# Dividing by the softmax sums after the values product instead of before it, in one layer of a hybrid sparse-attention and convolution encoder

## The chip, the cores and the metric

The kernel runs on one core of a Trainium2 chip. The metric is the device time of one execution in microseconds (us). The time of a version is the median of several executions. Engines are named as in the profile: PE (TensorE, matmuls; PEld is its weight loads), DVE (VectorE), ACT (ScalarE), POOL (GpSimd), SP (SyncE, which issues most of the DMAs).

## The reference, cut to what matters

One layer over 1024 prompt tokens and 8 running streams of 16 tokens each, each with 1024 cached frames. Every query attends to the keys that an indexer selected; in the kernel the selection is an additive mask, so attention is dense over the admissible keys with the unselected ones at -1e30. The part that the change touches:

```python
logits = jnp.einsum('bqhd,bqkhd->bqhk', q, k_sel).astype(jnp.float32) * (HEAD_DIM ** -0.5)
logits = logits + jnp.moveaxis(bias, -1, 2)
logits = jnp.where(valid[:, :, None, :], logits, NEG)
p = jax.nn.softmax(logits, axis=-1).astype(vals.dtype)
return jnp.einsum('bqhk,bqkhd->bqhd', p, v_sel)
```

Around it stand RMSNorms, the projection, the indexer with its top-k, a causal depthwise convolution with a LayerNorm and swish, the output projections with gates, and a SwiGLU feed-forward block. All data are 32-bit floats.

## The kernel before, in words

The program is written engine by engine: each engine has its own in-order queue, and the order in it is the order of the Python code. Engines meet at named semaphores (`S("...")`), which count finished instructions. `Chain.link` adds an instruction and waits for it on the same engine.

The stage in question runs from about 644 to 867 us of the span, between the projections and the product with `w_attn_out` and `w_conv_out` (`branches`). It is a software pipeline over `steps`: 32 prompt pairs and 8 samples. A pair is one query block b (128 queries, keys 0 to (b+1)*128) and two heads; the blocks come in the order 7, 0, 6, 1, 5, 2, 4, 3, four times. A unit is one head of a pair. Samples stand before the pairs 10, 13, 16, 19, 22, 25, 27 and 29. Every engine runs the same loop over i, from 0 to `len(steps) + 5`, and each does its own share in it:

- PE: `logits` of step i (L1063) into banks 0 to 3; `turn_p` transposes the probabilities of the second head of step i-2 into banks 4 and 5 (L1086); `weighted` (L1105) multiplies the values of step i-3 with the turned probabilities of both heads into bank 7, columns 0 to 127, head e in partitions 64e to 64e+63; `turn_p` for the first head of step i-1. A sample has `logits_s` (L1076), a `turn_p` of nine blocks, of which the ninth goes to bank 7 (L1092), `weighted_s` (L1120) and `turn_out` (L1127). `layer_sums` (L1046) of the convolution's layer norm stand at the loop's end for some i.
- DVE: `biased` (L1902) adds bias and mask to the logits of both heads of step i and keeps the row minimum of the negated sums; then `normalize` of the second head of step i-1 and of the first head of step i. `normalize` waits for the exponential, takes the reciprocal of the row sum (L1898) and multiplies the head's probabilities by it in SBUF, up to 128x1024 (L1899). Then `diagonal`, `scaled` (the sample's own division, after its product, L1945 and L1948), `less_mean` (L1883) and `over_std` (reciprocals L1889 for i = 8, products L1891 for i = 9), and for i = `len(steps)` `conv_low`, which forms the low halves of the convolution's result (L1699, three pieces) and, as its last line, of the first merge weights (`wab_low(0, 0, True)`).
- ACT: `turned_p` of the second head of step i-2 copies the turned probabilities from banks 4 and 5 to `pT` (L1505; L1507 for the sample's ninth block); `exps` (L1495) of the first head of step i, with the row sum; `attended` (L1513) copies bank 7 of step i-3 to `attnT`; `turned_p` of the first head of step i-1; `exps` of the second head of step i. `swish` (L1484) for i = 10 to 13 and `layer_norm` change ACT's function table. At the end ACT makes the high halves (L1547), and behind the loop those of the merge weights (L1554) and of `attnT` (L1563).
- POOL: masks and near-diagonal biases (L2392, L2396, L2401).

`weighted` waits until all earlier pairs are out of bank 7 (`attn_made`), and so does the ninth block of a sample's `turn_p`. The first `branches` products (L831 and the two lines after it) wait for the low half of the first weights. In the trace a float32 matmul of ordinary kind has two records, a transpose one.

Of the kernel before, what the change touches and what calls it, by code (L numbers as in the profile page):

```python
# [38 lines left out]
P = 128  # L39
# [87 lines left out]
def build(nc, A, O):  # L127
    with ExitStack() as ctx:
# [149 lines left out]
        cT = uT[:, :, 0:NTOK]  # L278
        NLOG = (PB - 2) * H
# [546 lines left out]
        def _(pe):  # L826
# [156 lines left out]
            l.then_inc(S("u_turned"), 1)  # L983
# [95 lines left out]
            def turn_p(unit):  # L1079
# [3 lines left out]
                if kind == "prompt":  # L1083
                    pe.wait_ge(S("p_made"), x + 1)
                    for k in range(units[x][0] + 1):
                        l = nc.tensor.transpose(bank(4, w=2)[:, tok(k)], lp[x % 4][:, tok(k)], ident)  # L1086
                else:
                    pe.wait_ge(S("exp_done"), u + 1)
                    for k in range(9):
                        if k == 8:  # L1090
                            pe.wait_ge(S("attn_made"), attended_by[unit_step[u]])
                        l = nc.tensor.transpose(bank(4, w=2)[:, tok(k)] if k < 8 else bank(7, P), lpS[:, tok(k)], ident)  # L1092
                l.then_inc(S("p_turned"), 1)

            def weighted(i, p):
# [6 lines left out]
                for k in range(b + 1):  # L1102
                    for e in range(2):
# [3 lines left out]
                        if k == b:  # L1107
                            l.then_inc(S("pv_done"), 1)

# [152 lines left out]
        def _(act):  # L1262
# [135 lines left out]
            for t in range(NCOL):  # L1398
                columns(t, t < NGLU)
                if t == NGLU + 1:  # L1400
                    act.wait_ge(S("u_turned"), 1)
# [108 lines left out]
            def attended(p):  # L1510
                b, c = pairs[p]
                act.wait_ge(S("pv_done"), 2 * p + 2)
                ac(attnT[:, c, tok(b)], bank(7, P), ACT.Copy).then_inc(S("attn_made"), 1)  # L1513
# [9 lines left out]
            for i in range(len(steps) + 6):  # L1523
# [12 lines left out]
                if step(i - 3, "prompt") is not None:  # L1536
                    attended(step(i - 3, "prompt"))
# [157 lines left out]
        def _(dve):  # L1695
# [42 lines left out]
            ve.tensor_reduce(ssq[:, 0:NT], ikn[:, :, 0:HD], AX.X, ALU.add).then_inc(S("ssik_made"), 1)  # L1738
# [99 lines left out]
            dve.wait_ge(S("u_turned"), 1)  # L1838
# [55 lines left out]
            def normalize(unit):  # L1894
                kind, n, u = unit
                e, p = n % 4, lp[n % 4][:, 0:(units[n][0] + 1) * P]
                dve.wait_ge(S("exp_done"), u + 1)
                ch.link(ve.reciprocal(rc[:, e:e + 1], sm[:, e:e + 1]))  # L1898
                ve.tensor_scalar(p, p, rc[:, e:e + 1], None, ALU.mult).then_inc(S("p_made"), 1)  # L1899
# [54 lines left out]
            def conv_low():  # L1954
# [4 lines left out]
                wab_low(0, 0, True)  # L1959
# [3 lines left out]
            for i in range(len(steps) + 6):  # L1963
# [4 lines left out]
                if second_unit(i - 1):  # L1968
                    normalize(second_unit(i - 1))
                if step(i, "prompt") is not None:  # L1970
                    normalize(first_unit(i))
# [6 lines left out]
                if 8 <= i < 10:  # L1978
                    for j in ((0, 1, 2), (3, 4, 5, 6))[i - 8]:
                        over_std(j)  # L1980
                if i == len(steps):
                    conv_low()

# [295 lines left out]
        def _(pool):  # L2279
# [29 lines left out]
            pool.wait_ge(S("ssik_made"), 1)  # L2309
# [188 lines left out]
```

## Time and profile before

| | us |
|---|---|
| median of 3 executions | 1866.43 (1864.42 to 1870.41) |
| profiled execution, its time | 1867.55 |
| profiled execution, its span | 1865.8 |
| PE busy in the span | 1762.4 |
| DVE busy in the span | 1219.7 |
| ACT busy in the span | 769.6 |
| mean granted TensorE clock | 0.988 of full |

The span goes from the first to the last instruction. Busy time is the time in which the engine had an instruction at work; waiting for semaphores is not in it. A count such as x64 is instructions, or records where one instruction leaves several.

### The profile page before, as it was taken

How to read it: one execution, taken by the hardware profiler on the slowest of the kernel's cores; microseconds unless marked ns; L12 is line 12 of the kernel's file. 1: busy time of each engine (PE TensorE's matmuls, PEld its weight loads, DVE VectorE, ACT ScalarE, POOL GpSimd, SP SyncE). 2: the span in 40 equal slices, each digit the busy share in tenths (PEclk: the TensorE clock that was granted, in tenths of full speed). 3: DMA queues.
4: the chain of work that ended last, by engine and by line, in shares of the span. 5: the costliest groups of instructions: out<-in, count | busy, mean ns of one | idle time of the engine just before them, and what ended most of it. 6: DMA issues, size and time to landing. Idle time of an engine off the chain costs nothing.

```text
span 1865.8 us, 30294 instructions
## 1 busy us (share of the span) xinstructions
PE 1762.4 (94%) x11736; PEld 1585.8 (85%) x11736; DVE 1219.7 (65%) x2158; ACT 769.6 (41%) x1657; POOL 386.1 (21%) x460
## 2 busy tenths in 40 slices
PE   6979989999999986998999999999999999999999
PEld 6937989999889854667988789999999999888887
DVE  4279798999999767766453576555555554444443
ACT  4376566512566267665122443332222222333332
POOL 4105322341784122430000001111111112000000
PEclk9999999999999998998999999999999999999999
DMA  6411112331212423784331212222222222657574
GB/s 199 72 53 46 35 40 78 101 105 62 81 52 66 137 64 132 257 290 182 144 119 72 87 52 88 77 71 71 71 72 77 72 77 94 213 172 238 173 240 154
DMA packets 92882, 209.23 MB, mean 112 GB/s; under 512 B 13334, under 2 KB 32694, under 8 KB 92484
## 3 DMA queue, kind: packets, MB, share of 16 engines
q1 hardware_dynamic: 86555, 193.26, 32.3%
q10 hardware_dynamic: 6192, 14.16, 1.9%
q8 instruction: 87, 1.43, 0.3%
q14 instruction: 48, 0.39, 0.1%
HBM read 167.77 MB, written 39.58 MB: 111 GB/s over the span
## 4 chain that ended last, share of the span: by engine, by line
PE 40%; issue 14%; DVE 3%; ACT 2%; DMA 1%; POOL 1%; SPq 1%; POOLq 0%; DVEq 0%; ACTq 0%
PE ps L831 12%; PE ps L833 12%; PE ps L832 12%; DVE buf L1699 1%; DMA buf<-f_scr 1%; PE ps L1086 1%; PE ps L1063 1%; ACT buf L1505 1%; DVE buf L2268 1%; DVE buf L1902 0%; PE ps L1120 0%; PE ps L1076 0%; PE ps L1105 0%; SPq L799 0%; ACT buf L1495 0%
## 5 line engine op out<-in xcount | busy, mean ns | idle before, releaser
L832 PE MATMUL ps<-buf,buf 128*128 128x288 f32 (+3 forms) x2660 | 877.0, 330 | 0.0
L833 PE MATMUL ps<-buf,buf 128*128 128x288 f32 (+3 forms) x2660 | 877.0, 330 | 0.0
L831 PE MATMUL ps<-buf,buf 128*128 128x288 f32 (+3 forms) x2484 | 829.3, 334 | 24.7 <-DVE buf L1699 11.8
L833 PEld LDWEIGHTS ps<-buf,buf 128*128 128x128 f32 (+1 forms) x2660 | 500.9, 188 | 24.5
L832 PEld LDWEIGHTS ps<-buf,buf 128*128 128x128 f32 (+1 forms) x2660 | 501.4, 188 | 23.5
L831 PEld LDWEIGHTS ps<-buf,buf 128*128 128x128 f32 (+1 forms) x2484 | 467.8, 188 | 55.6 <-DVE buf L1699 14.6
L1699 DVE TENSOR_TENSOR buf<-buf,buf 128x512 fp32r<-128x512 f32 (+7 forms) x356 | 313.4, 905 | 185.4 <-ACT buf L1690 122.1
L1850 DVE SCALAR_TENSOR_TENSOR buf<-buf,buf,buf 128x1024 f32<-128x1024 f32 x240 | 197.9, 866 | 4.0
L2423 POOL TENSOR_TENSOR buf<-buf,buf 128x288 f32<-128x288 f32 x88 | 78.9, 900 | 417.2 <-DVE buf L2138 375.6
L1789 DVE TENSOR_SCALAR_CACHE_REDUCE buf<-buf,buf 128x384 uint8<-128x384 f32 (+6 forms) x169 | 139.8, 887 | 1.2
L2314 POOL TENSOR_TENSOR buf<-buf,buf 128x256 fp32r<-128x256 f32 (+1 forms) x99 | 93.0, 972 | 188.7 <-ACT buf L1316 188.7
L1020 PE MATMUL ps<-buf,buf 128*128 128x256 f32 x432 | 124.5, 288 | 0.6 <-ACT buf L1373 0.6
L1022 PE MATMUL ps<-buf,buf 128*128 128x256 f32 x432 | 121.6, 282 | 0.0
L1021 PE MATMUL ps<-buf,buf 128*128 128x256 f32 x432 | 121.0, 280 | 0.0
L1690 ACT ACTIVATE buf<-buf 128x384 fp32r<-128x384 f32 x66 | 34.6, 525 | 186.5 <-DMA buf<-f_scr 170.5
L1643 ACT ACTIVATE buf<-ps 128x288 f32<-128x288 f32 x44 | 18.0, 410 | 216.7 <-DMA f_scr<-buf 198.4
L1362 ACT ACTIVATE buf<-buf,buf 128x1024 uint8<-128x1024 f32 x64 | 77.0, 1203 | 67.1 <-DVE buf L1808 36.3
L2070 DVE TENSOR_TENSOR buf<-buf,buf 128x512 f32<-128x512 f32 x88 | 58.2, 703 | 47.7 <-DMA buf<-in_w_ffn 47.0
L1611 ACT ACTIVATE buf<-buf 128x512 fp32r<-128x512 f32 x154 | 84.0, 621 | 3.3 <-DMA buf<-in_w_ffn 1.6
L1020 PEld LDWEIGHTS ps<-buf,buf 128*128 128x128 f32 x432 | 81.3, 188 | 0.9 <-ACT buf L1373 0.9
L1021 PEld LDWEIGHTS ps<-buf,buf 128*128 128x128 f32 x432 | 81.7, 189 | 0.0
L1022 PEld LDWEIGHTS ps<-buf,buf 128*128 128x128 f32 x432 | 81.6, 189 | 0.0
(203 smaller groups left out, 1963.2 us busy)
## 6 DMA issues: line engine op xcount, KB each, us to landing
buf<-in_w_ffn SPq DMA_DIRECT2D x66, 512.0 KB, 3.7
buf<-in_w_ffn SPq DMA_DIRECT2D x88, 256.0 KB, 2.7
buf<-in_cache_k SPq DMA_DIRECT2D x16, 1024.0 KB, 7.4
buf<-in_cache_v SPq DMA_DIRECT2D x16, 1024.0 KB, 10.4
f_scr<-buf SPq DMA_DIRECT2D x22, 576.0 KB, 4.1
buf<-f_scr SPq DMA_DIRECT2D x66, 192.0 KB, 3.9
buf<-in_w_cols SPq DMA_DIRECT2D x24, 512.0 KB, 4.1
buf<-in_x SPq DMA_DIRECT2D x18, 512.0 KB, 4.3
```

The lines of the kernel that those rows point to most:

```text
L831: mm(dst, whi, xhi, start=start, stop=False)
L832: mm(dst, whi, xlo, start=False, stop=False)
L833: return mm(dst, wlo, xhi, start=False, stop=stop)
L1020: mm(qkv_bank(q), hhi[:, t, k], wqhi[f][:, k], start=k == 0, stop=False)
L1021: mm(qkv_bank(q), hhi[:, t, k], wqlo[f][:, k], start=False, stop=False)
L1022: l = mm(qkv_bank(q), hlo[:, t, k], wqhi[f][:, k], start=False, stop=k == KD - 1)
L1611: ac(whi[e][p], wfull[e][p], ACT.Copy).then_inc(S("w_high"), 1)
L1699: return ve.tensor_tensor(lo, x, hi.bitcast(F32), ALU.subtract)
L1789: ch.add(ve.tensor_scalar(hits[j % 2][:, 0:L], sc, thrf[:, n:n + 1], None, op, ALU.add, accum_out=cnt[:, n:n + 1]))
L1850: ch.add(ve.scalar_tensor_tensor(out, x, w, out, ALU.mult, ALU.add))
L2314: return gp.tensor_tensor(lo, x, hi.bitcast(F32), ALU.subtract)
L2423: gp.tensor_tensor(b, b, x, ALU.mult).then_inc(S("fp_made"), 1)
```

## The change

The exponentials are transposed and multiplied with the values as they are. The multiplication by the inverse row sum moves behind the values product, whose result is turned (head dimension in partitions, queries in columns), so that the inverse sums are needed along a row. They get there by two matmuls a pair: the column `rc[:, r]` of 128 inverse sums, repeated over 64 stationary columns, times the identity gives 64 equal rows, in bank 7, columns 128 to 255. ACT copies these (`inverse_rows`, in place of `attended` in its queue) to `rcrow`, two buffers behind the convolution's columns of `uT`. DVE multiplies bank 7 by them into `attnT` (`attended`, now the last work of a DVE iteration but `conv_low`). DVE's `inverse_sum` keeps only the reciprocal. `turn_p` waits for the exponential instead of the normalised tile. `wab_low(0, 0, True)` moves from `conv_low` to behind the loop. Two semaphores are merged into others, which count one more.

```diff
+        rcrow = [uT[:, j, NTOK:NTOK + P] for j in range(2)]
...
-            l.then_inc(S("u_turned"), 1)
+            l.then_inc(S("state_turned"), 1)
...
                 if kind == "prompt":
-                    pe.wait_ge(S("p_made"), x + 1)
+                    pe.wait_ge(S("exp_done"), u + 1)
...
+                pe.wait_ge(S("rc_made"), 2 * p + 2)
+                for e in range(2):
+                    r = (2 * p + e) % 8
+                    l = mm(bank(7)[rows(e), P:2 * P], rc[:, r:r + 1].to_broadcast([P, HD]), ident)
+                l.then_inc(S("rc_spread"), 1)
...
-            def attended(p):
-                b, c = pairs[p]
-                act.wait_ge(S("pv_done"), 2 * p + 2)
-                ac(attnT[:, c, tok(b)], bank(7, P), ACT.Copy).then_inc(S("attn_made"), 1)
+            def inverse_rows(p):
+                act.wait_ge(S("rc_spread"), p + 1)
+                if p >= 2:
+                    act.wait_ge(S("attn_made"), p - 1)
+                ac(rcrow[p % 2], bank(7)[:, P:2 * P], ACT.Copy).then_inc(S("rcrow_made"), 1)
...
                 if step(i - 3, "prompt") is not None:
-                    attended(step(i - 3, "prompt"))
+                    inverse_rows(step(i - 3, "prompt"))
...
-            def normalize(unit):
+            def inverse_sum(unit):
                 kind, n, u = unit
-                e, p = n % 4, lp[n % 4][:, 0:(units[n][0] + 1) * P]
                 dve.wait_ge(S("exp_done"), u + 1)
-                ch.link(ve.reciprocal(rc[:, e:e + 1], sm[:, e:e + 1]))
-                ve.tensor_scalar(p, p, rc[:, e:e + 1], None, ALU.mult).then_inc(S("p_made"), 1)
+                if n >= 8:
+                    dve.wait_ge(S("rc_spread"), n // 2 - 3)
+                ve.reciprocal(rc[:, n % 8:n % 8 + 1], sm[:, n % 4:n % 4 + 1]).then_inc(S("rc_made"), 1)
+
+            def attended(p):
+                b, c = pairs[p]
+                dve.wait_ge(S("pv_done"), 2 * p + 2)
+                dve.wait_ge(S("rcrow_made"), p + 1)
+                ve.tensor_tensor(attnT[:, c, tok(b)], bank(7, P), rcrow[p % 2], ALU.mult).then_inc(S("attn_made"), 1)
...
                     dve.wait_ge(S("merge_high"), c + 1)
                     low(clo[:, :, tok(c, G)], cT[:, :, tok(c, G)], chi[:, :, tok(c, G)]).then_inc(S("merge_split"), 1)
-                wab_low(0, 0, True)
...
                 if second_unit(i - 1):
-                    normalize(second_unit(i - 1))
+                    inverse_sum(second_unit(i - 1))
                 if step(i, "prompt") is not None:
-                    normalize(first_unit(i))
+                    inverse_sum(first_unit(i))
...
                     for j in ((0, 1, 2), (3, 4, 5, 6))[i - 8]:
                         over_std(j)
+                if step(i - 3, "prompt") is not None:
+                    attended(step(i - 3, "prompt"))
                 if i == len(steps):
                     conv_low()
-
+            wab_low(0, 0, True)
```

## Rows read from the trace of the kernel before

**Rows 1.** The page, busy time, share and instructions of each engine.
```profile
PE 1762.4 (94%) x11736; PEld 1585.8 (85%) x11736; DVE 1219.7 (65%) x2158; ACT 769.6 (41%) x1657; POOL 386.1 (21%) x460
```

**Rows 2.** Stretches: length, busy PE, PEld, DVE, ACT, POOL, granted clock, DMA share, GB/s.
```profile
640.00:866.00 226.00, 187.64 (x1984) 123.33 (x1982) 150.89 (x424) 150.88 (x303) 68.02 (x88) 0.95 0.53 180
750.00:800.00 50.00, 46.58 (x593) 30.89 (x590) 37.26 (x116) 33.28 (x77) 17.80 (x24) 1.00 0.78 266
860.00:870.00 10.00, 4.65 (x24) 4.29 (x25) 7.58 (x6) 7.79 (x11) 0.00 (x0) 0.63 0.71 269
```

**Rows 3.** Groups by line: count | busy us, mean ns | idle us before, releaser.
```profile
L1899 DVE TENSOR_SCALAR buf<-buf,buf 128x1024 f32<-128x1024 f32 (+7 forms) x64 | 47.0, 734 | 2.3
L1898 DVE RECIPROCAL buf<-buf 128x1 f32<-128x1 f32 x64 | 10.1, 157 | 21.5 <-ACT buf L1495 21.5
L1513 ACT ACTIVATE buf<-ps 128x128 f32<-128x128 f32 x32 | 8.4, 263 | 2.5 <-PE ps L1105 2.2
L1948 DVE TENSOR_SCALAR buf<-ps,buf 128x128 f32<-128x128 f32 x8 | 2.8, 351 | 0.3
```

**Rows 4.** Waits, 644 to 866 us: who, for whom: us, times, longest.
```profile
DVE buf L1902 <- PE ps L1063: 36.8, 17, 12.4
ACT buf L1495 <- DVE buf L1902: 23.4, 20, 8.2
PEld ps L1086 <- ACT buf L1505: 22.8, 26, 4.0
PEld ps L1063 <- DVE buf L1902: 9.9, 7, 4.0
PE ps L1086 <- DVE buf L1899: 0.9, 2, 0.5
```

**Rows 5.** Order of time near 747 and 792 us: start, us, engine, line [idle before].
```profile
746.46 2.64 POOL L2401 TENSOR_TENSOR buf<-buf,buf 128x1152 f32<-128x1152 f32 x1
747.02 2.30 DVE L1899 TENSOR_SCALAR buf<-buf,buf 128x384 f32<-128x384 f32 x1
...
792.15 0.42 DVE L1899 TENSOR_SCALAR buf<-buf,buf 128x384 f32<-128x384 f32 x1
```

**Rows 6.** Order of time, PE's weight loads, 776 to 783 us.
```profile
776.25 1.73 PEld L1105 LDWEIGHTS ps<-buf,buf 128*64 128x64 f32 x32
...
781.05 0.20 PEld L1105 LDWEIGHTS ps<-buf,buf 128*64 128x64 f32 x4 [0.17 <-issue]
782.13 0.97 PEld L1092 LDWEIGHTS ps<-buf,buf 128*128 128x128 f32 x9 [0.88 <-ACT buf L1505]
```

**Rows 7.** Order of time at the ninth block of a sample.
```profile
764.77 0.26 ACT L1513 ACTIVATE buf<-ps 128x128 f32<-128x128 f32 x1
...
765.08 0.33 PE L1092 MATMUL ps<-buf,buf 128*128 128x128 f32 x1 [0.17 <-ACT buf L1513]
```

**Rows 8.** Order of time around the layer norm's reciprocals.
```profile
700.56 1.31 PE L1105 MATMUL ps<-buf,buf 128*64 128x128 f32 x20
...
701.33 7.73 DVE L1889 RECIPROCAL buf<-buf 128x384 f32<-128x384 f32 x3
...
709.71 3.50 PE L1076 MATMUL ps<-buf,buf 128*32 128x512 f32 x24 [6.81 <-issue]
...
709.98 1.01 ACT L1505 ACTIVATE buf<-ps 128x1024 f32<-128x1024 f32 x1
...
718.02 1.25 ACT L1495 ACTIVATE buf<-buf,buf 128x1152 f32<-128x1152 f32 x1 [1.42 <-DVE buf L1902]
```

**Rows 9.** Order of time at the end of the stage.
```profile
858.77 5.10 DVE L1699 TENSOR_TENSOR buf<-buf,buf 128x1536 fp32r<-128x1536 f32 x3 [2.89 <-ACT buf L1547]
...
862.77 1.98 PE L1105 MATMUL ps<-buf,buf 128*64 128x128 f32 x16 [3.44 <-ACT buf L1513]
864.79 0.28 ACT L1513 ACTIVATE buf<-ps 128x128 f32<-128x128 f32 x1 [2.17 <-PE ps L1105]
...
867.32 0.69 PE L831 MATMUL ps<-buf,buf 128*128 128x384 f32 x1 [2.58 <-DVE buf L1699]
```

More of the change, by code:

```diff
@@ L1400, in _ @@
                 if t == NGLU + 1:
-                    act.wait_ge(S("u_turned"), 1)
+                    act.wait_ge(S("state_turned"), 2)
                     ac(uo, bank(6), ACT.Copy).then_inc(S("uo_made"), 1)
@@ L1737, in _ @@
             ch.link(ve.tensor_tensor(ikn[:, :, 0:HD], ikwN[:, :, 0:HD], ikwN[:, :, 0:HD], ALU.mult))
-            ve.tensor_reduce(ssq[:, 0:NT], ikn[:, :, 0:HD], AX.X, ALU.add).then_inc(S("ssik_made"), 1)
+            ve.tensor_reduce(ssq[:, 0:NT], ikn[:, :, 0:HD], AX.X, ALU.add).then_inc(S("iw_made"), 1)
             dve.wait_ge(S("rik_made"), 1)
@@ L1836, in _ @@
                 ve.scalar_tensor_tensor(sc, hit[:, 0:L], NEG, sc, ALU.mult, ALU.add).then_inc(S("mask_made"), 1)
-            dve.wait_ge(S("u_turned"), 1)
+            dve.wait_ge(S("state_turned"), 2)
             dve.wait_ge(S("u_made"), 2 * CT)
@@ L2308, in _ @@
             ch.link(gp.tensor_scalar(qg, qg, HD ** -0.5, 0.0, ALU.mult, ALU.add))
-            pool.wait_ge(S("ssik_made"), 1)
+            pool.wait_ge(S("iw_made"), 2)
             ch.link(gp.tensor_scalar(msq[:, 0:NT], ssq[:, 0:NT], 1.0 / HD, EPS, ALU.mult, ALU.add))
```

## Prediction, written before the changed kernel was timed

> **What bounds the kernel now.** I read the profile's first part, then the stretches, then the waits of the attention stage, and last the order of time in four places. TensorE (PE) is busy for 94% of the span, VectorE (DVE) for 65%, ScalarE (ACT) for 41% [rows 1]. The change touches one stage, from 644 to 867 us. In the stretch around it, 640 to 866 us, PE is busy for 188 of 226 us and DVE for 151; between 750 and 800 us PE leaves 3.4 us of 50 free and DVE 12.7 [rows 2]. So DVE is not the queue that is full: its 64 normalising multiplications take 47.0 us of it [rows 3], but PE waited directly for one of them for only 0.9 us in all. Its larger waits are for ACT's copies of turned probabilities (22.8 us of the weight loads' idle time) and for DVE's bias instruction (9.9 us) [rows 4]. Many of these are round trips: PE turns a head into banks 4 and 5, ACT copies it away, and only then can PE turn the next. Such a wait moves with PE and does not shrink when DVE gets lighter.
>
> **What is removed, and what it is worth.** 64 multiplications of a mean 734 ns go, 47.0 us of DVE; the 64 reciprocals (157 ns) stay. ACT's 32 copies of 263 ns are replaced by 32 of the same size, so ACT's sum does not change. DVE gets 32 products of a PSUM tile of 128x128 with SBUF; the nearest row is the scaling of the sample's output, 351 ns [rows 3]. That is 11.2 us, so DVE's balance is -36. The renamed semaphores and their counts move nothing here: what they wait for is long over in this stage. The gain on the path is only what stood in front of somebody: the 0.9 us that PE waited, plus places where DVE's next bias instruction came late behind a normalisation. In the order of time I find two of those, near 696 and near 741 us: the mean 0.73 us [rows 3] less what DVE would have waited there anyway leaves some 0.4 and 0.3 us.
>
> One normalisation of 384 columns took 2.30 us while GpSimd's addition of 2.64 us ran beside it [rows 5]; both ended within 0.3 us of each other. So part of the 47.0 us is blocking and not work. The Trainium skill, SBUF — State Buffer, Who interferes with whom, says that an SBUF-to-SBUF tensor_scalar can take the port pair that the two engines share, one of them blocking for the whole instruction, while a DVE instruction with only one SBUF input outside those modes does not contend. The trace agrees with the blocking. By that rule the new product cannot be held up so, since its other input is PSUM, and DVE's next step after 747 us would start up to 1.9 us sooner. PE was idle there for under 0.8 us, so I take 0.2 us for this place in the sum, from the order of time and not from the page.
>
> **What PE gets.** Two matmuls a pair, each 64 stationary by 128 moving columns. The same shape is in the trace: the values of the shortest block, one key tile, are exactly two such matmuls, 0.20 us of weight loads in four records (at 781.05), with 0.17 us of issue ahead of the group [rows 6]. A group behind a wait of its own thus costs 0.37 us; 32 of them are 11.8 us. Without the 0.17 it would be 6.4 us; that is my lower bound. The trace shows no weight load from one repeated column; bounds are 0 and twice the 0.137 us of a normal load of this width, so 0 to 0.27 us a matmul more, and I take 0, since the load is as wide as the present ones [rows 6]. The Trainium skill, TensorE: Matmul & The Clock Gate, Back-to-back issue gap, gives 81 ns for each matmul of 128 columns in a stream with its weight load. In this trace four records need 0.20 us, some 50 ns each; by the page's figure a group would be 0.12 us dearer and 32 of them 3.9 us, an estimate of that page. The row decides.
>
> **Where the new group is hidden.** It stands between the values (iteration i-3) and the turning of the first head (i-1). Where PE waits at that very spot for ACT's copy, the group costs nothing: after the shortest block it waited 0.88 us, after the longest ones only for issue [rows 6]. From 751 to 857 us there are 17 groups of values; 4 are followed by 0.55 us or more, 3 by 0.23 to 0.33 us (of which 0.17 is issue), 10 by nothing. 17 x 0.37 = 6.3, less 4 x 0.37 = 1.5, less 0.3, is 4.5 us. Two more groups stand in iterations where the chain runs from PE's sample logits through DVE and ACT back to PE, and are covered: less 0.7. That leaves 3.8.
>
> **What gets later.** The transposed sample has a ninth block which PE writes to bank 7; it must wait until the previous pair is out of there. Today ACT's copy ended and PE started it 0.05 us later (764.77 + 0.26, then 765.08) [rows 7]. Afterwards ACT copies the spread inverses at that time, then DVE multiplies: 0.35 us plus two reciprocals ahead of it, 0.5 us later, and ACT's copy and PE's next values wait behind that. Where the step after the sample is short, DVE is free in time. I take 0.5 us for this sample and 0.1 for each of five others: 1.0. The dense part costs 4.8 us in all.
>
> **Two special places.** (a) In iteration 8 DVE takes the reciprocals of the layer norm, 7.73 us in one piece, and the new product is queued behind them. Today PE does a group of values (1.31 us at 700.56) and eight transposes under this cover, and waits 6.81 us only then [rows 8]. Afterwards those values must wait for the product behind the reciprocals. DVE reaches the reciprocals some 1.8 us sooner (two normalisations of some 0.7 us [rows 3], and the 0.4 of before). But the values, the spread, the transposes and ACT's copy of them (1.01 us) then all come after them, at the low clock: the copy starts 0.9 us after their end today and some 4.1 afterwards. ACT's chain, which changes function tables for swish and exponential until 739 us, had 1.42 us of idle time in front of the sample's exponential at 718.02 [rows 8]. -1.8 + 3.2 - 1.4 = 0. With the ninth block of the first sample (+0.4) and the small gains (-0.3, -0.2) I take 0 for all up to 751 us; bounds -3 and +2. The early part adds only two uncovered groups (0.7), which the 0.9 us pay for.
>
> (b) At the end DVE splits the convolution's result in three pieces, 5.10 us from 858.77 to 863.87. Today ACT empties bank 7 meanwhile and PE starts the last values at 862.77 [rows 9]. Afterwards DVE's product for the pair before stands behind the split: 863.87 + 0.35, so PE starts about 1.5 us later. Its last group adds the spread at half clock, 0.55 us (the low clock shows in the 1.98 us of 16 records; the granted clock was 0.63 of full there [rows 2]), and another 0.15 in hand-overs. From there the path is the old one: ACT 0.28, high half of the weights, their low half on DVE, first product at 867.32 [rows 9]. That the low half moves behind the loop costs nothing: it waits for ACT's half anyway. (b) costs +2.2 us, bounds 0.7 and 3.5.
>
> Sum: 0 + 4.8 + 2.2 = +7.0 us. The profiled execution took 1867.55 us (span 1865.8 us), 1.1 us above the median; 1867.55 + 7.0 = 1874.6, and on the median's basis 1866.43 + 7.0 = 1873.4 us.
>
> **Rivals.** The bound of a visible difference is 0.3%, 5.6 us.
> 1. The group is cheap: issue is overlapped (0.20 us a group), and more of it lies under PE's waits. Then 17 x 0.20 - 4 x 0.20 - 0.7 = 1.9, with 1.5 at the end and -1 early: 1868.8 us, no visible difference. For it: in places PE takes a group of values without any issue gap (776.25 [rows 6]). Against it: 0.17 us stands before nearly every group behind a wait.
> 2. Faster: DVE is what keeps ACT late. ACT's exponential waited 23.4 us for DVE's bias instruction, 8.2 of them at the reciprocals [rows 4]; if the 36 us taken from DVE let it run ahead, and half of PE's 22.8 us of waits for ACT go, the sum is 7.0 - 11.4 = -4.4, at best -9: 1862.0 (1857 to 1864). It decides where DVE's queue, not PE's logits, gives the start of the bias instruction. Against it: DVE itself waited 36.8 us for those logits [rows 4], so in most steps it is already early. The blocking beside GpSimd works in this direction too (384 columns took 0.42 us at 792.15 and 2.30 us at 747.02 [rows 5]), but again only where DVE is late.
> 3. Much slower: the product becomes the release of every values group. It stands at the end of DVE's iteration, behind both bias instructions and a reciprocal that waits for the exponential. It decides when it ends later than ACT's copy of the first head plus PE's turning of the second, some 0.5 us for short blocks, 2 us for long. If it is late by 0.3 us in each of 32 pairs, or if weight loads from one column are twice as long, it costs 9 us more: 1883 us.
> That the change does not do what it says would be the full multiplications still there: their 64 rows must vanish.
>
> **How the numbers follow.** Forecast (1869 to 1878) 0.50, of it 0.40 above +5.6 us; rival 1 0.22, within; rival 2 0.14, of it 0.11 visible; rival 3 0.14, all visible. Faster 0.11, slower 0.54, the same 0.35. The range reaches to 1863.5, leaving out nearly all of rival 2, and to 1880, leaving out half of rival 3: 0.2 outside.
>
> **What would show it.** The 64 multiplications are gone and DVE's busy time falls by about 36 us. PE has 128 more records of 128*64, 128x128. The stage's values groups are followed by four more records, with some 0.17 us ahead of them. The values near 700 us stand behind the reciprocals. The last values start 0.4 us behind DVE's split, and the first product of the next stage comes 2 us later against the start of DVE's split (867.32 - 858.77 = 8.55 us today). Between 751 and 857 us PE's idle time hardly shrinks. It is wrong if ACT's waits for the bias instruction shrink strongly and the stage ends before 867 us, or if PE waits for DVE's product in most pairs.

## The result, and the profile after

The changed kernel takes 1870.03 us (median of 20, 1866.89 to 1875.13), the kernel before 1866.24 us (median of 20 beside it): 3.8 us more, a ratio of 1.0021 with a 95% interval of 1.0014 to 1.0028. It is slower, clear of the noise, by less than the 0.3% that the prediction took as its bound. The profiled execution took 1871.21 us, its span is 1869.4 us (before 1867.55 and 1865.8), the mean granted clock 0.987 (before 0.988).

The page's busy times of the changed kernel, beside [rows 1]:

```profile
PE 1771.1 (95%) x11864; PEld 1592.9 (85%) x11864; DVE 1184.0 (63%) x2126; ACT 770.4 (41%) x1657; POOL 383.5 (21%) x460
```

DVE is busy for 35.7 us less, and PE has 128 more records. DVE got what it was to get, and the kernel is slower. The stretch from 750 to 800 us, as in [rows 2], after (length, then busy PE, PEld, DVE, ACT, POOL, granted clock, DMA share, GB/s):

```profile
750.00:800.00 50.00, 47.64 (x619) 32.05 (x617) 26.61 (x102) 32.70 (x77) 16.64 (x23) 1.00 0.74 250
```

DVE's work in it went from 37.3 to 26.6 us and PE's rose from 46.6 to 47.6: PE was the fuller engine there and is more so now. The groups of the new instructions in the stage, and the values, as in [rows 3] (count, then busy us, mean ns, then idle us before and who ended it):

```profile
L1106 PE MATMUL ps<-buf,buf 128*64 128x128 f32 x576 | 40.7, 288 | 14.0 <-DVE buf L1912 12.4 <-ACT buf L1513 1.5
L1106 PEld LDWEIGHTS ps<-buf,buf 128*64 128x64 f32 x576 | 32.8, 142 | 21.1 <-issue 16.1 <-ACT buf L1513 4.6
L1113 PE MATMUL ps<-buf,buf 128*64 128x128 f32 x128 | 13.4, 286 | 0.0
L1912 DVE TENSOR_TENSOR buf<-ps,buf 128x128 f32<-128x128 f32 x32 | 9.3, 290 | 18.5 <-ACT buf L1520 17.6
L1113 PEld LDWEIGHTS ps<-buf,buf 128*64 128x64 f32 x128 | 8.9, 146 | 0.0
```

A load from one repeated column is no dearer than another (146 against 142 ns), the spread (L1113) never had idle time in front of it, and the product (L1912) takes 290 ns, not the 351 assumed. The waits in the stage, to be held against [rows 4] (who, for whom: us, times, longest):

```profile
PEld ps L1087 <- ACT buf L1511: 20.7, 28, 2.0
ACT buf L1501 <- DVE buf L1915: 17.3, 16, 6.9
...
PE ps L1106 <- DVE buf L1912: 7.7, 1, 7.7
...
PEld ps L1093 <- DVE buf L1912: 4.3, 7, 2.1
```

The exponential's wait for the bias instruction (now L1501 for L1915) shrank from 23.4 to 17.3 us; the weight loads' wait for ACT's copies hardly moved (22.8 to 20.7). Two waits are new, both for the product: one of 7.7 us by the values, and seven by the ninth block of the samples (L1093), 4.3 us. Half of the latter, 2.1 us, is the first sample's, and not all of it is extra: before, the ninth block waited in two samples for ACT's copy, 1.3 us in all.

**The one long wait**, in the order of time around the layer norm's reciprocals, beside [rows 8]:

```profile
699.99 7.73 DVE L1896 RECIPROCAL buf<-buf 128x384 f32<-128x384 f32 x3
...
707.75 0.29 DVE L1912 TENSOR_TENSOR buf<-ps,buf 128x128 f32<-128x128 f32 x1
...
708.19 2.40 PE L1106 MATMUL ps<-buf,buf 128*64 128x128 f32 x20 [7.70 <-DVE buf L1912]
...
710.35 0.67 PE L1113 MATMUL ps<-buf,buf 128*64 128x128 f32 x4
...
710.95 1.97 PE L1087 MATMUL ps<-buf,buf 128*128 128x128 f32 x8
...
712.96 1.03 ACT L1511 ACTIVATE buf<-ps 128x1024 f32<-128x1024 f32 x1 [1.62 <-PE ps L1087]
...
719.24 1.25 ACT L1501 ACTIVATE buf<-buf,buf 128x1152 f32<-128x1152 f32 x1
```

The product stands behind 7.73 us of reciprocals, and the values, the spread and eight transposes, which before ran under their cover, come one after the other behind it. ACT's copy starts 5.2 us after the reciprocals' end, before 0.9.

**The ninth block** of a sample, beside [rows 7]:

```profile
765.20 1.09 PE L1093 MATMUL ps<-buf,buf 128*128 128x128 f32 x8
...
765.93 0.25 ACT L1520 ACTIVATE buf<-ps 128x128 f32<-128x128 f32 x1
...
766.07 0.16 DVE L1906 RECIPROCAL buf<-buf 128x1 f32<-128x1 f32 x1
...
766.28 0.29 DVE L1912 TENSOR_TENSOR buf<-ps,buf 128x128 f32<-128x128 f32 x1
...
766.63 0.33 PE L1093 MATMUL ps<-buf,buf 128*128 128x128 f32 x1 [0.34 <-DVE buf L1912]
```

ACT was done at 766.18, but the product still followed a bias instruction and a reciprocal on DVE, and PE stood still for 0.34 us. **The end of the stage**, beside [rows 9]:

```profile
862.51 5.10 DVE L1706 TENSOR_TENSOR buf<-buf,buf 128x1536 fp32r<-128x1536 f32 x3 [1.91 <-ACT buf L1554]
...
866.08 0.27 ACT L1520 ACTIVATE buf<-ps 128x128 f32<-128x128 f32 x1
867.52 0.28 DVE L1912 TENSOR_TENSOR buf<-ps,buf 128x128 f32<-128x128 f32 x1
...
867.95 1.97 PE L1106 MATMUL ps<-buf,buf 128*64 128x128 f32 x16 [4.67 <-DVE buf L1912]
...
872.92 0.69 PE L832 MATMUL ps<-buf,buf 128*128 128x384 f32 x1 [2.57 <-DVE buf L1706]
```

ACT's copy is made at 866.35, and bank 7 is free only at 867.8, because the product waited for DVE's split. The next stage's first product comes 10.41 us after the start of the split, before 8.55.

**Where the time came from.** I cut the stage at four points of PE's order: its first logits, the first logits after 751 us (the 18th of 40 groups), the last group of logits, the first product of the next stage. Each length is a difference of two starts in one trace (before: 644.47, 751.38, 849.29 and 867.32). The last two columns are the medians against the kernel before in the same comparison. The kernels under the second row are the experiments below.

| change against before, us | early | dense | end | stage | whole, median | ratio (95%) |
|---|---|---|---|---|---|---|
| length before | 106.91 | 97.91 | 18.03 | 222.85 | | |
| changed kernel | +1.25 | +2.58 | +2.00 | +5.8 | +3.8 | 1.0021 (1.0014 to 1.0028) |
| double_spread | +2.3 | +4.1 | +2.7 | +9.1 | +6.9 | 1.0041 (1.0026 to 1.0056) |
| no_spread | +0.9 | +3.1 | +1.4 | +5.4 | +4.6 | 1.0026 (1.0016 to 1.0036) |
| relief_only | -2.2 | -0.2 | -0.9 | -3.3 | -5.1 | 0.9970 (0.9959 to 0.9980) |
| relief_and_spread | -1.7 | +1.0 | +0.6 | -0.1 | -3.9 | 0.9976 (0.9967 to 0.9986) |
| product_first | -1.7 | +2.1 | +2.0 | +2.3 | +1.3 | 1.0004 (0.9995 to 1.0013) |
| split_later | +1.3 | +2.6 | +0.6 | +4.4 | +3.6 | 1.0020 (1.0010 to 1.0030) |
| first_and_split_later | -1.3 | +2.1 | +0.6 | +1.3 | +0.3 | 1.0006 (0.9994 to 1.0017) |
| early_and_first | +4.1 | +6.6 | +2.5 | +13.2 | +13.1 | 1.0070 (1.0057 to 1.0084) |
| between_biases | +9.3 | +13.4 | -0.5 | +22.2 | +19.7 | 1.0099 (1.0083 to 1.0114) |
| product_lazy | -1.1 | +1.1 | +0.2 | +0.2 | -1.7 | 0.9991 (0.9982 to 1.0000) |
| product_lazy_near | -0.3 | +1.1 | +0.8 | +1.6 | -1.0 | 0.9997 (0.9985 to 1.0008) |

In every row the whole is 0 to 4 us less than the stage. The stage is read from one execution each. Outside it no trace differs by work, but the stage's start lies anywhere from 641.9 to 647.1 us, and the rest behind it takes 998.5 us in the trace of before and 996.5 in that after; the profiled execution of before was also 1.1 us above its median. So a stage length says where time is, a median how much.

### The profile page after: what moved, and what is told of

Read it like the earlier page. It is cut to its first block, busy times and chain, and to the rows that moved or that the text cites. A ratio compares the mean times of both kernels' runs of the same rounds, so it can differ in the third digit from the quotient of the medians.

```text
span 1869.4 us, 30635 instructions
## 1 busy us (share of the span) xinstructions
PE 1771.1 (95%) x11864; PEld 1592.9 (85%) x11864; DVE 1184.0 (63%) x2126; ACT 770.4 (41%) x1657; POOL 383.5 (21%) x460
## 4 chain that ended last, share of the span: by engine, by line
PE 59%; issue 17%; DVE 12%; POOL 5%; ACT 4%; DMA 2%; SPq 1%; POOLq 0%; DVEq 0%; ACTq 0%
PE ps L832 16%; PE ps L834 16%; PE ps L833 16%; DVE buf L1796 5%; PE ps L1023 2%; PE ps L1021 2%; PE ps L1022 2%; DVE buf L1772 2%; PE ps L1087 1%; DVE buf L1706 1%; PE ps L1064 1%; POOL buf L2388 1%; PE ps L1047 1%; ACT buf L1368 1%; PE ps L1106 1%
```

## The experiments

Three causes were to be told apart. The first, H where a letter is used, is the **held bank**: bank 7 is given back by DVE's product, at its place in DVE's queue, and no longer by ACT's copy; with its two special places, the reciprocals and the split. The second, T, is **TensorE's work**: the 32 spreads. The third is the **relief**: what the 47.0 us of multiplications taken from DVE bring by themselves. (DVE's balance in the changed kernel is -36, because 32 products come in; their own work is counted with the held bank.) All edits are against the changed kernel unless another is named.

**Double the spread.** In the spread of PE:

```diff
-                for e in range(2):
+                for e in (0, 1, 0, 1):
```

> The changed kernel with every spread done twice: 128 matmuls instead of 64, the result unchanged. Theory T (TensorE is full in this stage, so the spread is paid in most pairs, 0.22 us a group as the changed kernel's trace shows, about a quarter of the groups lying under waits): 32 x 0.22 us less a quarter is +5 us against the changed kernel, about 1875 us or 1.0048 of before. Theory S (the spread is hidden, and the 3.8 us come from where the new product stands in VectorE's queue): less than +1.5 us against the changed kernel.

Measured: 1873.24 us, 3.2 us over the changed kernel's median, of it 1.5 in the dense part. The groups of the spread:

```profile
L1113 PE MATMUL ps<-buf,buf 128*64 128x128 f32 x256 | 20.6, 282 | 0.0
```

The 3.2 us lie between the two theories, which wanted some 5 us and under 1.5 us, so this run alone decides nothing. 32 groups of four more records at 0.22 us are 7.0 us, so about half of the second set lay under waits. At the low clock, behind the reciprocals, the set of eight took 1.10 us against 0.67 for four.

**Leave the spread out.** ACT and `inverse_sum` wait for the values instead. The spread over rows is missing, so that the prompt attention is divided by something else.

```diff
-                pe.wait_ge(S("rc_made"), 2 * p + 2)
-                for e in range(2):
-                    r = (2 * p + e) % 8
-                    l = mm(bank(7)[rows(e), P:2 * P], rc[:, r:r + 1].to_broadcast([P, HD]), ident)
-                l.then_inc(S("rc_spread"), 1)
...
-                act.wait_ge(S("rc_spread"), p + 1)
+                act.wait_ge(S("pv_done"), 2 * p + 2)
```

> The changed kernel without the two spread matmuls of each pair; ScalarE still copies that part of bank 7, waiting for the values instead. It leaves out the spreading of the inverse sums, so its prompt attention is not divided rightly. Theory T: -4 to -5 us against the changed kernel, 1865.5 us, the same as before or up to 0.1% faster. Theory S: within 1 us of the changed kernel, about 1869.5 us.

Measured: 1870.93 us, as slow as the changed kernel, where theory T wanted 4 to 5 us less. With that the theory that the spread is the main cost falls. Its stage is only 0.4 us shorter, partly because this trace shows a lower granted clock: 0.97 between 742 and 800 us, where the changed kernel has 1.00, and 0.75 against 0.79 between 701 and 742. From 783 us on both run at full clock and can be held against each other, step by step; there the changed kernel loses 1.4 us to before (+2.17 to +3.60) and this one 0.9 (+2.05 to +2.93), so that the spread is worth some 0.5 there. Three jumps, of 0.34, 0.43 and 0.27 us, make up more than the whole of the 0.9; each is at a sample, where the ninth block waits for the product. They are in the changed kernel too, and not in relief_and_spread below, where no product holds the bank.

**The relief alone**, made from the kernel before. The multiplication goes, nothing comes in its place, so the prompt attention is not divided at all.

```diff
-                    pe.wait_ge(S("p_made"), x + 1)
+                    pe.wait_ge(S("exp_done"), u + 1)
...
-                ch.link(ve.reciprocal(rc[:, e:e + 1], sm[:, e:e + 1]))
-                ve.tensor_scalar(p, p, rc[:, e:e + 1], None, ALU.mult).then_inc(S("p_made"), 1)
+                ve.reciprocal(rc[:, e:e + 1], sm[:, e:e + 1]).then_inc(S("p_made"), 1)
```

> The kernel before with the 64 multiplications of the probabilities left out and nothing put in their place (the reciprocals stay, TensorE turns the exponentials): it leaves out the division of the prompt attention. It measures what 47 us less on VectorE are worth alone. Theory T (VectorE was not the full queue): -1 to -3 us against before, 1863.5 to 1865.5 us. Rival R (VectorE keeps ScalarE and so TensorE late): -6 us or more, 1860 us or less; then the change gained much and gave more back.

Measured: 1861.33 us, 5.1 us below before (3.7 to 7.7 by the interval), between the 1 to 3 us of theory T and the 6 of rival R. The dense part gains only 0.2 us. Of the 3.3 us by which the stage is shorter in the trace, 2.2 are in the early part; there the chain of work that ended last runs mostly over ACT's table loads, exponentials and copies (718 to 740 us in the trace of before). The other 0.9 us are at the end, and they are no gain of the relief, as the next experiment shows. Two lines of the order of time in the early part:

```profile
698.00 7.73 DVE L1889 RECIPROCAL buf<-buf 128x384 f32<-128x384 f32 x3
...
713.96 1.26 ACT L1495 ACTIVATE buf<-buf,buf 128x1152 f32<-128x1152 f32 x1 [0.77 <-DVE buf L1901]
```

Counted from the stage's start in each trace, the sample's exponential comes at 72.02 us here, at 73.55 before, and at 75.00 in the changed kernel.

**Relief and spread, bank 7 released by ACT.** After the spread ACT copies the values of bank 7 straight into `attnT`, as before; DVE has no product. The division is left out.

```diff
-                if p >= 2:
-                    act.wait_ge(S("attn_made"), p - 1)
-                ac(rcrow[p % 2], bank(7)[:, P:2 * P], ACT.Copy).then_inc(S("rcrow_made"), 1)
+                ac(attnT[:, c, tok(b)], bank(7, P), ACT.Copy).then_inc(S("attn_made"), 1)
...
-                if step(i - 3, "prompt") is not None:
-                    attended(step(i - 3, "prompt"))
```

> The changed kernel without VectorE's product: the spread matmuls stay, ScalarE copies the values' result from bank 7 itself, as in the kernel before. It leaves out the division of the prompt attention. Against relief_only (1861.3 us) it has the spread alone in addition; against the changed kernel it lacks the second hop through VectorE. Theory H (after the first runs: the spread costs little, the hop from TensorE over ScalarE to VectorE and its place in the queue cost most): 1862 to 1864 us, 6 to 8 us under the changed kernel. Theory T (TensorE's added work is most of the loss): 1866 us or more, within 4 us of the changed kernel.

Measured: 1862.70 us. This splits the change in two. The product and its place in the queue cost 7.3 us by the medians (1870.03 less 1862.70) and 5.9 by the stages. The spread costs 1.4 us by the medians (1862.70 less 1861.33) and 3.2 by the stages: 0.5 early, 1.2 in the dense part, 1.5 at the end. Of the 1.5 at the end 0.9 belong to the clock and not to the spread. The last values are the same 16 records, after nearly the same wait, in relief_only (first line) and here (second):

```profile
857.80 1.09 PE L1105 MATMUL ps<-buf,buf 128*64 128x128 f32 x16 [3.45 <-ACT buf L1513]
```

```profile
860.92 1.98 PE L1106 MATMUL ps<-buf,buf 128*64 128x128 f32 x16 [3.23 <-ACT buf L1519]
```

The granted clock was 1.00 there in relief_only (857.7 to 858.9 us) and 0.50 here (860.9 to 862.9 us), as in before (1.98 us) and in the changed kernel (1.97 us). So the -0.9 of relief_only at the end is this group alone, and some 0.6 us at the end are left for the spread. Whether other executions of relief_only were granted the higher clock there is not known; each kernel has one trace. The values near 700 us, in the order of time:

```profile
699.36 7.73 DVE L1895 RECIPROCAL buf<-buf 128x384 f32<-128x384 f32 x3
...
699.79 1.31 PE L1106 MATMUL ps<-buf,buf 128*64 128x128 f32 x20
```

The values near 700 us are back under the cover of the reciprocals.

**The product before the reciprocals.**

```diff
                     inverse_sum(first_unit(i))
+                if step(i - 3, "prompt") is not None:
+                    attended(step(i - 3, "prompt"))
...
                         over_std(j)
-                if step(i - 3, "prompt") is not None:
-                    attended(step(i - 3, "prompt"))
```

> The changed kernel with VectorE's product moved ahead of the sample's diagonal, the sample's scaling and the layer norm's steps in each iteration, right behind the inverse sums; so it stands ahead of the 7.7 us of reciprocals in iteration 8 and of the 5.2 us of products in iteration 9. If the place behind them costs what the trace shows (TensorE's values group near 708 us waits 7.7 us, and ScalarE's chain afterwards is about 1 us later than before), then -1 to -1.5 us against the changed kernel. If that cost lay under ScalarE's table loads, within 0.5 us of it.

Measured: 1867.71 us, 2.3 us below the changed kernel, more than the 1 to 1.5 us expected. The early part improves by 3.0 us and the dense part by 0.5 (+2.1 against +2.6); the end is as in the changed kernel (+2.0). The order of time:

```profile
698.82 0.29 DVE L1912 TENSOR_TENSOR buf<-ps,buf 128x128 f32<-128x128 f32 x1
699.73 7.73 DVE L1896 RECIPROCAL buf<-buf 128x384 f32<-128x384 f32 x3
699.85 1.31 PE L1106 MATMUL ps<-buf,buf 128*64 128x128 f32 x20
```

**The split one iteration later.** ACT's high half and DVE's split move from `i == len(steps)` to the next iteration:

```diff
-                if i == len(steps):
+                if i == len(steps) + 1:
```

> The changed kernel with the last conversions moved one iteration later on both engines: ScalarE makes the high halves of the convolution's result after it copied the spread sums of the pair before the last, and VectorE splits them after that pair's product. The last values should then start some 4 us sooner, while the conversions start 1.5 to 2.5 us later. If the queueing of the product behind the split (5.1 us) is what costs the 1.9 us at the end of the stage, -1 to -2 us against the changed kernel. If the end hangs on ScalarE's sum of conversions instead, 0 to +1.5 us.

Measured: 1870.20 us, no change. The trace shows the wait gone, the last values start right behind a product that is not held up:

```profile
866.56 0.29 DVE L1912 TENSOR_TENSOR buf<-ps,buf 128x128 f32<-128x128 f32 x1 [3.10 <-ACT buf L1520]
...
867.00 1.09 PE L1106 MATMUL ps<-buf,buf 128*64 128x128 f32 x16 [0.86 <-DVE buf L1912]
...
867.86 5.10 DVE L1706 TENSOR_TENSOR buf<-buf,buf 128x1536 fp32r<-128x1536 f32 x3 [1.01 <-ACT buf L1554]
...
874.34 0.69 PE L832 MATMUL ps<-buf,buf 128*128 128x384 f32 x1 [6.04 <-DVE buf L1706]
```

but now the first product waits for the low half of the weights, which stands behind the split and the last product in DVE's queue. The end is 1.4 us shorter by the trace, as the first expectation had it, with nothing of it in the median, as the second had it. Why not is open. With both moves together:

> The changed kernel with both changes of place, of product_first and of split_later: the product ahead of the layer norm's steps, and the last conversions one iteration later. The order of time of split_later showed the way from the last logits to the next stage's first product 1.4 us shorter (18.6 against 20.0 us), though its time did not move clearly. If the two places are all that the second hop costs, 1.4 us under product_first, 1866.3 us. Theory H says that bank 7's release over VectorE also costs in the ordinary steps (about 1.5 us), so that it stays 2 to 3 us above product_lazy.

Measured: 1866.71 us, level with the kernel before; its three parts (-1.3, +2.1, +0.6) are near the better ones of the two single moves. Against product_first alone it is 1.0 us less, which these intervals don't tell from nothing. It was expected at 1866.3 us if the two places were the whole cost of the held bank, and 2 to 3 us above product_lazy if not; it stands 1.9 us above product_lazy, and that does not tell the two apart.

**The spread early.** If the spread stood ahead of the values, ACT's copy of the rows could be done by the time the values end. The spread moves in front of the turning of the second head, ACT's copy to the front of its iteration, the product as in product_first. In none of these kernels does PE write a bank while another engine reads it, so the values then have to wait for ACT's copy. The spread, at its earlier place, takes over the wait for the previous pair's product. Of the edit only the new wait is shown:

```diff
-                if p:
-                    pe.wait_ge(S("attn_made"), p)
+                pe.wait_ge(S("rcrow_made"), p + 1)
```

> The changed kernel with VectorE's product as in product_first, and the spread moved ahead of the turning of the second head, where TensorE often waits for ScalarE's copy; ScalarE copies the spread rows first in its iteration, and TensorE's values wait for that copy. If the spread then lies under waits and the hop is shorter (the product needs only the values and not a copy made after the exponential), 2 to 3 us under product_first, 1865 us, level with before or slightly faster. If the new wait of the values for ScalarE's copy takes its place, equal to product_first or up to 3 us slower.

Measured: 1879.62 us, 12 us above product_first. The waits of the weight loads, in which L1105 is the values and L1118 the spread:

```profile
PEld ps L1105 <- issue: 25.3, 31, 4.4
...
PEld ps L1118 <- issue: 12.1, 26, 1.1
```

In the same window the changed kernel has 16.1 us there for the values (7.9 at the reciprocals, 4.9 at the end of the stage, mostly 0.17 elsewhere) and none for the spread. "Issue" hides for whom the values waited, but the order of time shows it:

```profile
789.70 0.28 ACT L1527 ACTIVATE buf<-ps 128x128 f32<-128x128 f32 x1 [0.19 <-PE ps L1118]
...
790.08 1.75 PE L1105 MATMUL ps<-buf,buf 128*64 128x128 f32 x28 [0.42 <-issue]
```

The values start 0.10 us after the end of ACT's copy. In 19 of the 32 pairs they start within 0.15 us of it, and 23.9 of the 26.1 us of idle time before all 32 groups stand there. The spread did not wait for the product in most pairs: that had ended 1.1 us or more before in all but three. So it is ACT's copy that the values wait for. The edit costs 12 us over product_first, where the expectation had 3 at most; how much of it is this wait and how much the spread's new place is not known.

**The product between the two bias instructions**, on top of the last, with the split later:

> As early_and_first, but VectorE's product stands between the bias instructions of the first and of the second head, and the last conversions are moved as in split_later. If the ninth block's wait for the product (some 0.3 us in each of seven samples) and the end of the stage are the rest of the loss, 1 to 3 us under early_and_first, about 1863 us. If the product, waiting there for TensorE's values, holds up the second bias instruction and with it the next logits, 2 us or more slower than early_and_first.

Measured: 1886.21 us, the slowest. DVE's waits:

```profile
DVE buf L1922 <- PE ps L1064: 54.4, 27, 12.4
...
DVE buf L1919 <- PE ps L1105: 49.4, 28, 5.6
```

The product (L1919) now waits for the values in 28 of 32 pairs, with the second bias instruction queued behind it, and ACT's exponential behind that. That is 6.6 us more than early_and_first. The expectation named this case, with 2 us or more. In these two runs a wait put in too early cost 12 and 18.5 us over product_first, against 7.3 us for the release that comes late.

**The lazy product.** ACT copies both halves of bank 7, values and rows, in one instruction (128x256), and that copy releases the bank. DVE multiplies from SBUF into `attnT` an iteration later (product_lazy, i-4) or in the same one (product_lazy_near, i-3):

```diff
-        rcrow = [uT[:, j, NTOK:NTOK + P] for j in range(2)]
+        both = [uT[:, j, NTOK:NTOK + 2 * P] for j in range(CT)]
...
-                if p >= 2:
-                    act.wait_ge(S("attn_made"), p - 1)
-                ac(rcrow[p % 2], bank(7)[:, P:2 * P], ACT.Copy).then_inc(S("rcrow_made"), 1)
+                if p >= CT:
+                    act.wait_ge(S("divided"), p - CT + 1)
+                ac(both[p % CT], bank(7, 2 * P), ACT.Copy).then_inc(S("attn_made"), 1)
...
-                dve.wait_ge(S("pv_done"), 2 * p + 2)
-                dve.wait_ge(S("rcrow_made"), p + 1)
-                ve.tensor_tensor(attnT[:, c, tok(b)], bank(7, P), rcrow[p % 2], ALU.mult).then_inc(S("attn_made"), 1)
+                dve.wait_ge(S("attn_made"), p + 1)
+                ve.tensor_tensor(attnT[:, c, tok(b)], both[p % CT][:, 0:P], both[p % CT][:, P:2 * P], ALU.mult)\
+                    .then_inc(S("divided"), 1)
```

> All the work of the changed kernel, but nobody waits for VectorE's product: ScalarE copies values and spread sums together out of bank 7 (256 columns instead of 128, one of four buffers) and so frees the bank; VectorE multiplies in SBUF one iteration later, ahead of the layer norm's steps. The result is unchanged. Theory H (the hop over VectorE that frees bank 7 and its place in the queue cost what the relief gained): equal to relief_and_spread within 1.5 us, 1862.5 to 1864 us, 3 to 4 us faster than before and 6 us faster than the changed kernel. Rival: VectorE's 32 products or ScalarE's longer copies (0.12 us each, 3.8 us in all) cost in themselves: 1866 us or more.

> As product_lazy, but VectorE multiplies in the same iteration in which ScalarE copies (three steps behind the logits instead of four), so VectorE's queue may wait for ScalarE. Theory H: within 1 us of product_lazy, since no engine waits for the product before the end of the stage. If VectorE's own waiting in its queue matters: 1 to 3 us slower than product_lazy.

Measured: 1864.77 and 1865.45 us. The first is 5.3 us below the changed kernel, and their intervals lie apart. It is 1.7 us below the kernel before (ratio 0.9991, interval 0.9982 to 1.0000), the lowest median of those that compute everything, though hardly clear of no difference. It falls between the 1862.5 to 1864 us of theory H and the 1866 us of its rival. The second is within 1 us of the first, as expected. Its order of time at the two special places:

```profile
700.14 0.37 ACT L1520 ACTIVATE buf<-ps 128x256 f32<-128x256 f32 x1
...
701.64 1.31 PE L1106 MATMUL ps<-buf,buf 128*64 128x128 f32 x20
...
859.71 5.10 DVE L1706 TENSOR_TENSOR buf<-buf,buf 128x1536 fp32r<-128x1536 f32 x3 [3.57 <-ACT buf L1554]
...
863.28 0.38 ACT L1520 ACTIVATE buf<-ps 128x256 f32<-128x256 f32 x1
...
863.81 1.37 PE L1106 MATMUL ps<-buf,buf 128*64 128x128 f32 x16 [3.33 <-ACT buf L1520]
...
868.28 0.69 PE L832 MATMUL ps<-buf,buf 128*128 128x384 f32 x1 [2.68 <-DVE buf L1706]
```

The values near 700 us run under the reciprocals, and the last values start 0.15 us after the end of ACT's copy (863.66), while DVE is still at its split. Nothing is left out here: the same matmuls, the same division, DVE's 32 products among it, and 5.3 us come back. So it is the held bank, the release and not the work of the products, that made the changed kernel slow. From relief_and_spread it is 2.1 us away by the medians and 0.3 by the stages; ACT's longer copies (mean 372 ns) and DVE's products stand against that, and the runs don't split it further.

## Why the prediction was right and where it was wrong

The forecast was 1873.4 us within 1863.5 to 1880, and slower as the likeliest sign. The time lies in the range, the sign is right, and +7.0 was nearly double the measured +3.8. By its steps:

- **Removed and added, right.** DVE -36 us of busy time: measured -35.7. 128 records, no multiplications, product 0.06 us cheaper than taken.
- **The group of the spread, mis-sized.** I charged 0.20 us plus 0.17 of issue ahead of it. It takes 0.22 us in its own stream, and no group has idle time in front (0.0 in the rows above). The row I leaned on (0.17 before the shortest block in [rows 6]) is idle time of the weight loads alone: PE's matmuls before it (780.63, 0.49 us) still ran when the group began at 781.05. Nor does it belong to every group behind a wait. In the kernel before it stands ahead of 20 of the 31 groups of values, between the transposes and the values, and none of the copies that they wait for had ended less than 0.6 us earlier; behind a copy that had just ended the values started after 0.11 us. Between the values and the spread, two groups of the same shape, it never stands. What brings it no run shows. So the dense part's 3.8 us was 1.2 by relief_and_spread against relief_only. My lower bound of 6.4 us for 32 groups (7.0 by 0.22 us each) was the value to take; rival 1 was nearer on this term, with 1.9 us.
- **The ninth block, right in kind, small in sum.** I took 1.0 us for all samples; the dense part of the changed kernel is 1.6 us longer than that of relief_and_spread, and the jumps of no_spread show it at the samples, 0.27 to 0.43 us each, where I had 0.1 for most.
- **Sum of the dense part:** +4.8 predicted, +2.6 by the trace.
- **The early part, mis-sized by 1.2 us.** I took 0 (-1.8 + 3.2 - 1.4). DVE reached the reciprocals 1.1 us sooner instead of 1.8 (699.99 - 644.24 against 701.33 - 644.47), and ACT's copy came 4.3 us later behind their end instead of 3.2 (5.2 less 0.9), as values, spread and transposes all ran one behind the other, at a granted clock of 0.50 between 708.2 and 712.9 us. Both errors go the same way. The sample's exponential came 1.45 us later in the stage, and the early part ended at +1.25. By cause: I had -3.2 for the relief (the 1.8, the small gains of 0.5 and the 0.9 us that PE waited), measured -2.2; 2.2 for the held bank (3.2 less 1.4, and the first sample's 0.4), measured 2.9; 0.7 for the spread, measured 0.5.
- **The end, right.** +2.2 predicted, +2.0 by the trace, and the values start 0.34 us behind the split, as forecast. By relief_only and relief_and_spread it is made of -0.9 for the relief, +1.5 for the spread and +1.4 for the held bank (I had 1.65). Without the 0.9 us of clock in the trace of relief_only the first is nothing, as I had it, and the second 0.6 (I had 0.55). That it costs as much in the whole is not shown: split_later takes 1.4 us off the end in its trace, and nothing off the median.
- **Rival 2** was true of the relief and not of the change. The lighter DVE is worth 5.1 us, near its -4.4. In relief_only ACT's waits for the bias instruction fell from 23.4 to 17.9 us, as the rival had it, but PE's waits for ACT only from 22.8 to 20.0 and not by half, and the gain is in the early part. That the size came out near is luck. The held bank takes more than the gain back.
- **Rival 3** needed a product that is late in most pairs. It was late for PE by 7.7 us at the reciprocals, by 4.7 at the end of the stage (where PE had waited 3.4 before) and seven times at samples, so its 9 us did not come. between_biases shows what the mechanism costs where it does hold.

Set beside the three causes: my terms and what was measured. My relief was -3.2 us (1.8 at the reciprocals, 0.3 and 0.2 of small gains, 0.9 set against the early groups), measured -5.1. My held bank was +4.9 (3.2 less 1.4 of slack, 0.4, 1.0, 1.5 and 0.15), measured +7.3. My spread was +5.1 (3.8, 0.7 and 0.55), measured +1.4. The errors (measured less mine) are -1.9, +2.4 and -3.7, which is the 3.2 us by which the forecast was too high. These are differences of medians with some 2 us of interval each. By the stages the three are -3.3, +5.9 and +3.2, and without the 0.9 us of clock -2.4, +5.9 and +2.3. In each of these readings the held bank is the largest cause, I had it too small, and the spread too dear by more than anything else. Whether I had the relief too small or too large the readings don't agree on. So the step that was off is the price of the spread. That the forecast came as near as 3.2 us is in part luck: the held bank's error went the other way and made up for some of it.

**Still open:** some 2 us between stage lengths and medians, in split_later above all; and how much of the spread's 1.4 us (3.2 by the stages) is there in the changed kernel, since leaving it out there saved nothing that the median shows. The lower clock in that profiled execution would fit, but one trace proves nothing for the other executions.

## What to carry to other kernels

When an instruction moves to another engine, ask first what its end releases: here 36 us of DVE's work were saved, and more than the gain was lost because the release of one PSUM bank went to the end of another queue. What brought 5.3 us back was to leave the copy that empties the bank where it was and to do the arithmetic later from SBUF, out of the way of any release. And before a gap in front of a group is charged to each new group, look at which groups have it: here 0.17 us of idle weight loads stood between transposes and values with all copies long made, and never between the values and the spread of the same shape.

## What the hardware showed that I had not expected

The product from SBUF in product_lazy took 0.27 us at 751.06 and 2.60 us beside GpSimd's addition; the product from PSUM took 0.29 us beside the same addition. First product_lazy, then the changed kernel:

```profile
746.21 2.62 POOL L2415 TENSOR_TENSOR buf<-buf,buf 128x1152 f32<-128x1152 f32 x1
...
746.38 2.60 DVE L1911 TENSOR_TENSOR buf<-buf 128x128 f32<-128x128 f32 x1
```

```profile
748.03 2.63 POOL L2415 TENSOR_TENSOR buf<-buf,buf 128x1152 f32<-128x1152 f32 x1
...
748.20 0.29 DVE L1912 TENSOR_TENSOR buf<-ps,buf 128x128 f32<-128x128 f32 x1
```

The Trainium skill, SBUF — State Buffer, Who interferes with whom, says that a DVE instruction with two SBUF inputs contends with a GpSimd instruction that reads SBUF, and that one with at most one SBUF input, outside the two-port modes, does not. The trace agrees with both halves in these rows. It does not always show in DVE's time: 10 of the 32 lazy products took over 0.3 us, each beside a GpSimd instruction, but others took 0.27 us with one beside them, the one at 751.06 among them. The lazy product pays for this with a mean of 483 ns against 290, and can afford it, since no bank waits for its end.

A group of four small records behind values of the same shape starts without any gap: 128 records, 0.0 us of idle time. And 47.0 us of multiplications taken from DVE in the whole stage, with blocking beside GpSimd among it, moved the dense part by 0.2 us.
